# A decoder layer on eight cores: the row of running maxima gets its own buffer, its broadcast two, and small loads are laid out and paced anew

### What does this kernel compute?

```python
def mlstm_chunk(carry, inp):
    C0, n0, m0 = carry
    q, k, v, ig, lf = inp
    b = jnp.cumsum(lf, axis=-1)
    g = b + m0[..., None]
    mask = jnp.tril(jnp.ones((T, T), dtype=bool))
    dmat = jnp.where(mask, b[..., :, None] - b[..., None, :] + ig[..., None, :], -jnp.inf)
    m = jnp.maximum(g, jnp.max(dmat, axis=-1))                # running-max stabiliser per token
    inter = jnp.exp(g - m)
    qk = jnp.einsum('bhtk,bhsk->bhts', q, k) * jnp.exp(dmat - m[..., None])
    num = inter[..., None] * jnp.einsum('bhtk,bhkv->bhtv', q, C0) + jnp.einsum('bhts,bhsv->bhtv', qk, v)
    den = inter * jnp.einsum('bhtk,bhk->bht', q, n0) + jnp.sum(qk, axis=-1)
    h = num / jnp.maximum(jnp.abs(den), jnp.exp(-m))[..., None]
    ...
def block(x, ...):
    u, q, k, v, o, ig, lf = mixer_inputs(x, norm1, w_in, b_gate)
    pool_out = pool_mix(u_ext, pos, w_pool, pool_scale)
    h, mstate = run_mlstm(q, k, v, ig, lf)
    x = x + mixer_output(pool_out, h, o, head_gain, w_out, x.dtype)
    x = x + channel_mixer(x, norm2, w_up, w_down)    # (relu(rmsnorm(x) w_up))**2 w_down
```

### Which lines change?

The row of maxima moves from the `rows` tile into a tile `tt` with a key of its own. The broadcast target `interB` becomes two buffers, and so two DMA semaphores. The product with a mask on GpSimd becomes an `affine_select` in place. Scans no longer read a row of zeros. Gate weights and sample normalisers come as one [128, 128] array, gains as [128, 20], gate biases and sample maxima as [4, 18], prepared on the host; matrix states, w_pool and several outputs are laid out with the partition first. The loads of x for tiles 2, 3 and 4 wait until the weight block wkv0, wuq0 or wout0 has landed. The planner's priorities and its estimate of DMA latency change too.

```diff
-PRE, FRONT, MID, TAIL, POOLP, OGP = -20, -20, -70, 60, 0, 20
+PRE, FRONT, MID, TAIL, POOLP, OGP = -100, 20, 60, 90, 40, 0
...
-                o.end = b + 1.5
+                o.end = b + (5.0 if r == self.HW_BUSY else 2.3 if q == 'hw' else 1.5)
...
-        rows = [sb("rows%d" % i, [4, 6, 128]) for i in range(2)]
+        rows = [sb("rows%d" % i, [4, 5, 128]) for i in range(2)]
+        tt = [sb("tt%d" % i, [4, 128]) for i in range(2)]
-        Dt = sb("Dt", [128, 4, 128]); interB = sb("interB", [128, 4, 128])
+        Dt = sb("Dt", [128, 4, 128]); interBs = [sb("interB%d" % i, [128, 4, 128]) for i in range(2)]
...
-        DMA(0, 'act', gst[0:8, :], norm1.rearrange("(k p) -> k p", p=128), [], ['gst'], 'g1', 4e3)
-        DMA(0, 'act', gst[8:16, :], norm2.rearrange("(k p) -> k p", p=128), [], ['gst2'], 'g2', 4e3)
-        DMA(0, 'act', gst[16:20, :], pool_scale.rearrange("(k p) -> k p", p=128), [], ['gst3'], 'g3', 2e3)
-        DMA(0, 'act', gates_f[:], w_in.rearrange("(k p) c -> p k c", p=128)[:, :, 2560:2568], [], ['gates_f'], 'gf', 200e3)
+        DMA(0, 'sp', earl[:], early[:, :], [], ['earl'], 'earl', 64e3)
+        DMA(0, 'sp', gvec[:], gcols[:, :], [], ['gvec'], 'gvec', 10e3)
+        DMA(0, 'sp', rowc[:], rowin[:, :], [], ['rowc'], 'rowc', 1e3)
...
-        P(6, [tr(B[bS][:, 480:500], gst[:, :], ident_f[0:20, 0:20])], ['gst', 'gst2', 'gst3', 'ident_f'], [bk(bS)], 0.3)
-        V(6, vcp(gvec[:], B[bS][:, 480:500]), [bk(bS)], ['gvec'], 0.2)
...
+        XAFTER = {2: ['wkv0'], 3: ['wuq0'], 4: ['wout0']}
...
-            DMA(100 * pos - 150, 'sp', xt[s][:], xp[128 * i:128 * i + 128, :], [], ['xt%d' % s], 'x%d' % s, 512e3)
+            DMA(100 * pos - 150, 'sp', xt[s][:], xp[128 * i:128 * i + 128, :], XAFTER.get(pos, []), ['xt%d' % s], 'x%d' % s, 512e3)
...
-            lsig(pr, rw, rk, b, 128)
+            mr = tt[s2]; mk = 'tt%d' % s2
+            lsig(pr, rw, rk, mr, mk, b, 128)
...
-            V(pr, vts(rw[:, MR, :], rw[:, MM, :], Mc, ALU.subtract), [rk, pk], [rk], 0.27)
-            DMA(pr, 'sp', mrd[i].rearrange("(h t) -> h t", h=4), rw[:, MR, :], [rk], ['mrd%d' % i], 'mrw%d' % s2, 2e3)
+            V(pr, vts(mr[:, :], rw[:, MM, :], Mc, ALU.subtract), [rk, pk], [mk], 0.27)
+            DMA(pr, 'sp', mrd[i].rearrange("(h t) -> h t", h=4), mr[:, :], [mk], ['mrd%d' % i], 'mrw%d' % s2, 2e3)
             V(pr, vts(r_[0:4, :], rw[:, AA, :], Mc, ALU.subtract), [rk, pk], [ak_], 0.27)
-            V(pr, vts(rw[:, WS, :], r_[0:4, :], rw[:, MR, 127:128], ALU.subtract), [rk, ak_], [rk], 0.27)
+            V(pr, vts(rw[:, WS, :], r_[0:4, :], mr[:, 127:128], ALU.subtract), [rk, mk, ak_], [rk], 0.27)
...
-            DMA(pr, 'sp', interB[:].rearrange("p h t -> p (h t)"), mrd[i].partition_broadcast(128), ['mrd%d' % i], ['interB'], 'mrr', 256e3)
+            interB = interBs[s2]; ibk = 'interB%d' % s2
+            DMA(pr, 'sp', interB[:].rearrange("p h t -> p (h t)"), mrd[i].partition_broadcast(128), ['mrd%d' % i], [ibk], 'mrr%d' % s2, 256e3)
...
-            G(pr, gtt(Dt[:], Dt[:], maskC[:].unsqueeze(1).to_broadcast([128, 4, 128]), ALU.mult), ['Dt', 'maskC'], ['Dt'], cG(512))
-            V(pr, vtt(qs[:], qT[s2][:], interB[:], ALU.mult), [qk_, 'interB'], ['qs'], cV(512))
+            asel(pr, Dt[:], [[0, 4], [1, 128]], ALU.is_ge, 0, -1, 'Dt', cG(512))
+            V(pr, vtt(qs[:], qT[s2][:], interB[:], ALU.mult), [qk_, ibk], ['qs'], cV(512))
...
-        sCv = sC.rearrange("j h k v -> k (j h) v")
-        Csv = C_s.rearrange("j h k v -> k (j h) v")
+        sCv = sC
+        Csv = C_s
```

More of the change, by code:

```diff
@@ L365, in build @@
     xp = din("xp", [SEQ, D]); xs = din("xs", [64, D]); meta = din("meta", [16, D])
[L366 to L370, removed]
+    spool = din("spool", [16, 15, 512]); sC = din("sC", [128, 64, 128])
+    early = din("early", [128, 128]); gcols = din("gcols", [128, 20]); rowin = din("rowin", [4, 18])
+    w_in = din("w_in", [D, INC])
+    w_pool = din("w_pool", [128, 4, 128])
+    head_gain = din("head_gain", [512]); w_out = din("w_out", [D, D])
     w_up = din("w_up", [D, DFF]); w_down = din("w_down", [DFF, D]); norm_f = din("norm_f", [D])
     yp = dout("yp", [SEQ, D]); ys = dout("ys", [64, D])
-    pool_p = dout("pool_p", [15, 512]); C_p = dout("C_p", [4, 128, 128]); n_p = dout("n_p", [4, 128])
+    pool_p = dout("pool_p", [15, 512]); C_p = dout("C_p", [128, 4, 128]); n_p = dout("n_p", [4, 128])
     m_p = dout("m_p", [1, 4])
-    pool_s = dout("pool_s", [16, 15, 512]); C_s = dout("C_s", [16, 4, 128, 128])
-    n_s = dout("n_s", [16, 4, 128]); m_s = dout("m_s", [16, 4])
+    pool_s = dout("pool_s", [16, 15, 512]); C_s = dout("C_s", [128, 64, 128])
+    n_s = dout("n_s", [64, 128]); m_s = dout("m_s", [4, 16])
     x2d = nc.dram_tensor("x2d", [NT * 128, D], F32, kind="Internal").ap()
@@ L481, in build @@
         gcol1 = gvec[:, 0:8]; gcol2 = gvec[:, 8:16]; pscol = gvec[:, 16:20]
-        bi_col = sb("bi_col", [4, 1]); bf_col = sb("bf_col", [4, 1])
+        rowc = sb("rowc", [4, 18])
+        m0r = rowc[:, 0:16]; bi_col = rowc[:, 16:17]; bf_col = rowc[:, 17:18]
         NX = 4
@@ L513, in build @@
         mixh = sb("mixh", [128, 512], BF16)
-        hj = sb("hj", [128, 128], BF16)
         numS = sb("numS", [128, 4, 129])
@@ L523, in build @@
         colS = sb("colS", [80, 24])
[L524 to L527, removed]
+        decr = sb("decr", [4, 16]); msr = sb("msr", [4, 16]); mpr = sb("mpr", [4, 1])
         mix_end = base[0]
@@ L543, in build @@
         wps = sb("wps", [128, 4, 128], at=t_off["xn2T1"][0] + 2048)
-        gates_f = sb("gates_f", [128, 8, 8], at=a0 + 7168)
+        earl = sb("earl", [128, 128], at=a0 + 7168)
+        gates_f = earl[:, 0:64].rearrange("p (k c) -> p k c", c=8); n0f = earl[:, 64:128]
+        n1s = sb("n1s", [128, 4, 16], at=a0 + 7680)
         bank = pl.newbank
@@ L553, in build @@
         pl.split('xt0', 'xt0m')
[L554 to L557, removed]
         pl.place('wog', *pl.span['wo'])
@@ L607, in build @@
             memset(9, vt[i][:, :, 128:130], 1.0, 'vt%d' % i, 0.2)
-        memset(9, maskC[:], 1.0, 'maskC', 0.3)
-        asel(9, maskC[:], [[1, 128]], ALU.is_ge, 0, -1, 'maskC', 0.4)
         for g, w in enumerate(WIN):
@@ L624, in build @@
             G(20, gtt(ap, ap, ident_f[0:64, 0:64], ALU.subtract), ['bandu', 'ident_f'], ['bandu'], 0.3)
[L626 to L630, removed]
+        DMA(20, 'sp', wps[:], w_pool[:, :, :], ['wkv1'], ['wps'], 'wps', 256e3)
         G(20, lambda: nc.gpsimd.tensor_copy(out=w_pool_sb[:], in_=wps[:]), ['wps'], ['w_pool_sb'], 1.0)
@@ L635, in build @@
         DMA(2000, 'sp', pool_s[:, 0:11, :], spool[:, 4:15, :], ['wup31'], ['o_pool_s'], 'pool_s', 360e3)
-        bS = bank('T')
-        P(6, [tr(B[bS][:, 480:500], gst[:, :], ident_f[0:20, 0:20])], ['gst', 'gst2', 'gst3', 'ident_f'], [bk(bS)], 0.3)
-        V(6, vcp(gvec[:], B[bS][:, 480:500]), [bk(bS)], ['gvec'], 0.2)
-        V(1, vcp(wo3[:, :, 512:516], gates_f[:, :, 0:4]), ['gates_f', 'wog'], ['wog'], 0.2)
-        V(1, vcp(wo3[:, :, 544:548], gates_f[:, :, 4:8]), ['gates_f', 'wog'], ['wog'], 0.2)
+        V(1, vcp(wo3[:, :, 512:516], gates_f[:, :, 0:4]), ['earl', 'wog'], ['wog'], 0.2)
+        V(1, vcp(wo3[:, :, 544:548], gates_f[:, :, 4:8]), ['earl', 'wog'], ['wog'], 0.2)
         for h2 in range(2):
@@ L653, in build @@
                     [], ['wup%d%d' % (blk, h2)], 'Lwup%d%d' % (blk, h2), 2048e3)
-        XF, TT, LF, FF, AA, MM = range(6)
-        MR, WS, MNEG = TT, LF, XF
+        XF, LF, FF, AA, MM = range(5)
+        WS, MNEG = LF, XF
         def rstd(pr, stt, key, c, n):
@@ L692, in gates, with lsig, scan @@
             return b
[L694 to L702, removed]
+        def lsig(pr, rw, rk, mr, mk, b, n):
+            V(pr, vts(rw[:, XF, 0:n], B[b][32:36, 0:n], bf_col, ALU.add), [bk(b), 'rowc'], [rk], 0.33)
+            V(pr, vstt(mr[:, 0:n], rw[:, XF, 0:n], -1.0, rw[:, XF, 0:n], ALU.mult, ALU.max), [rk], [mk], 0.28)
+            A(pr, act(mr[:, 0:n], mr[:, 0:n], AF.Exp, scale=-1.0), [mk], [mk], 0.3)
+            A(pr, act(mr[:, 0:n], mr[:, 0:n], AF.Ln, bias=1.0), [mk], [mk], 0.3)
+            V(pr, vstt(rw[:, LF, 0:n], rw[:, XF, 0:n], 0.0, mr[:, 0:n], ALU.min, ALU.subtract), [rk, mk], [rk], 0.28)
+        def scan(out, d, init, op0, op1):
+            return lambda: nc.vector.tensor_tensor_scan(out=out, data0=d, data1=d, initial=init, op0=op0, op1=op1)
+        XAFTER = {2: ['wkv0'], 3: ['wuq0'], 4: ['wout0']}
         def xload(pos):
@@ L718, in front_sp @@
             b = gates(pr, X, xk, n)
-            lsig(pr, rw, rk, b, n)
-            V(pr, scan(rw[:, FF, 64:80], rw[:, LF, 64:80], zeros4[:, 0:16], 0.0, ALU.add), [rk, 'zeros4'], [rk], 0.3)
+            mr = tt[0]; mk = 'tt0'
+            lsig(pr, rw, rk, mr, mk, b, n)
+            V(pr, scan(rw[:, FF, 64:80], rw[:, LF, 64:80], 0.0, ALU.add, ALU.min), [rk], [rk], 0.3)
             r3 = lambda r: rw[:, r, 0:64].rearrange("h (j t) -> h j t", t=4)
-            lf3, F3, A3, M3, MR3 = r3(LF), r3(FF), r3(AA), r3(MM), r3(MR)
```

(78 more changed lines are left out.)

15 lines of the change are left out of this document (3 added, 12 removed).

### What does the profiler show before the change?

The page is one execution under the profiler, slowest core; times in us unless marked ns, Lnnn a source line. Parts: engine busy times, 40 slices in busy tenths (PEclk is TensorE's granted clock), DMA queues, the critical chain, the costliest instruction groups (busy, mean ns, idle before and its releaser), DMA issues.

```text
span 869.6 us, 16652 instructions; the slowest of 8 cores (854.2 to 869.6 us)
## 1 busy us (share of the span) xinstructions
PE 775.0 (89%) x6669; PEld 533.9 (61%) x6669; DVE 442.0 (51%) x954; ACT 366.8 (42%) x867; POOL 174.7 (20%) x239
## 2 busy tenths in 40 slices
PE   0539776799999999999999997899899999999996
PEld 0427563578678987787787776758474444444442
DVE  0412767668775678687676864442132434331212
ACT  3502455676856468667567643333120101010101
POOL 8202433134215103243031241000000101000000
PEclk9866998799999999999999999899899999999999
DMA  9999994352342214311312349979455666654411
GB/s 183 120 139 173 150 181 69 66 146 52 90 124 61 81 61 121 94 62 62 121 34 92 110 92 198 177 217 213 101 185 193 210 192 208 188 160 155 168 51 48
DMA packets 64843, 111.87 MB, mean 129 GB/s; under 512 B 12807, under 2 KB 31967, under 8 KB 62702
## 3 DMA queue, kind: packets, MB, share of 16 engines
q1 hardware_dynamic: 23394, 67.48, 24.2%
q0 software_dynamic: 21104, 26.22, 22.6%
q10 hardware_dynamic: 20268, 17.12, 6.4%
HBM read 97.72 MB, written 39.65 MB: 158 GB/s over the span
## 4 chain that ended last, share of the span: by engine, by line
PE 59%; DMA 18%; DVE 11%; ACT 5%; issue 4%; POOL 2%; SPq 0%; POOLq 0%; ACTq 0%; DVEq 0%
PE B L427 57%; DMA wkv<-w_in 4%; DMA mrd<-rows 4%; DMA aTd<-ast 3%; DMA interB<-mrd 3%; PE B L430 2%; DMA xdn<-w_down 2%; DVE ast L433 2%; DMA wdn<-w_down 2%; ACT Dt L424 1%; DVE zt L436 1%; DVE Cf L436 1%; DVE mixh L436 1%; DMA pool_p<-upt 1%; DVE Pt L433 1%
## 5 line engine op out<-in xcount | busy, mean ns | idle before, releaser
L427 PE MATMUL B<-xn2T,wup 128*128 128x256 bf16 (+1 forms) x2304 | 253.0, 268 | 11.1 <-ACT rr L424 6.5
L427 PEld LDWEIGHTS B<-xn2T,wup 128*128 128x128 bf16 x2304 | 206.7, 99 | 37.7 <-ACT rr L424 7.0
L427 PE MATMUL B<-wdn,aTl 128*128 128x512 bf16 (+1 forms) x952 | 214.3, 382 | 4.1 <-DMA xdn<-w_down 4.1
L427 PEld LDWEIGHTS B<-wdn,aTl 128*128 128x128 bf16 (+1 forms) x952 | 93.5, 99 | 115.9 <-DMA xdn<-w_down 4.6
L433 DVE TENSOR_TENSOR xt<-xt,B 128x512 f32<-128x512 f32 (+1 forms) x68 | 46.5, 684 | 176.8 <-PE B L427 176.4
L433 DVE TENSOR_TENSOR ast<-rr 128x512 bf16<-128x512 f32 x132 | 104.0, 789 | 61.3 <-ACT rr L424 37.0
L424 ACT ACTIVATE rr<-B 128x512 f32<-128x512 f32 x132 | 78.2, 593 | 108.5 <-PE B L427 59.6
L424 ACT ACTIVATE junk<-xt 128x1024 bf16<-128x1024 f32 (+1 forms) x17 | 18.0, 1057 | 196.7 <-DVE xt L433 196.7
L427 PE MATMUL B<-w_out_sb,mixT 128*128 128x512 bf16 (+1 forms) x272 | 65.3, 390 | 4.7 <-ACT mixT L424 4.7
L427 PE MATMUL B<-xnT,wuq 128*128 128x128 bf16 (+2 forms) x1088 | 66.0, 220 | 0.5 <-ACT vt L424 0.5
L427 PEld LDWEIGHTS B<-xnT,wuq 128*128 128x128 bf16 x1088 | 62.2, 100 | 3.7 <-ACT vt L424 1.2
(11 more groups left out here) (201 smaller groups left out, 905.5 us busy)
## 6 DMA issues: line engine op xcount, KB each, us to landing
aTd<-ast SPq DMA_DIRECT2D x32, 512.0 KB, 4.0
aTl<-aTd SPq DMA_DIRECT2D x16, 1024.0 KB, 5.5
xt<-xp SPq DMA_DIRECT2D x16, 512.0 KB, 4.2
wup<-w_up POOLq DMA_DIRECT2D x8, 1024.0 KB, 43.0
x2d<-xt SPq DMA_DIRECT2D x16, 512.0 KB, 2.7
xt<-x2d SPq DMA_DIRECT2D x16, 512.0 KB, 3.7
yp<-xt ACTq DMA_DIRECT2D x16, 512.0 KB, 3.0
wdn<-w_down POOLq DMA_DIRECT2D x7, 1024.0 KB, 16.8
```

The source lines that it names most:

```text
L427: return lambda: nc.tensor.matmul(out, lhsT=lhsT, rhs=rhs, start=start, stop=stop)
```

### How fast was the old version?

| | |
|---|---|
| time, median of 3 runs | 870.46 us |
| profiled execution: its time / span of its slowest core | 870.69 / 869.6 us |
| busy, TensorE / VectorE / ScalarE / GpSimd | 775.0 / 442.0 / 366.8 / 174.7 us |
| DMA moved, packets | 111.87 MB, 64843 packets, 12807 of them under 512 B |
| chain that ended last, by engine | PE 59%, DMA 18%, DVE 11%, ACT 5%, issue 4%, POOL 2% |
| of the chain: mrd<-rows, interB<-mrd, wkv<-w_in | 4%, 3%, 4% |

### What did the forecast say?

Up to 150 us a chain of weights' arrival and the maxima row's DRAM trip was taken to bound, then TensorE. Terms 13 + 7 + 3 + 2, or 25 us, of 870, less a little, gave 846 us, between 832 and 861.

### Did it help?

The edit saved 4.9% of the run time.

The kernel takes 829.18 us (median) where before takes 870.35 us measured beside it: ratio 0.9513, 95% interval 0.9486 to 0.954. That is 4.9% faster. All ratios leave disturbed runs out, and each is against the kernel before on the same chip.

The account below looks back on a forecast made before the run.

Parts of the forecast that it names:

- hardly any: From about 152 us on TensorE is nearly always busy, so the change was said to bring almost nothing there.
- Where it acts: Gain only in the first 150 us; afterwards TensorE, busy 141.92 of 148 us, needs less or faster work.
- The store's wait: First 150 us: own buffer takes three VectorE waits, 31 us, off the chain; 13 us sure, 7 from later stores.
- The weights' arrival: Early queue: paced x loads leave it to the weights, so wkv comes some 3 us sooner.
- Small inputs and outputs: Small inputs in few packets and one transposition less: 2 us; outputs had no term.
- The way to the other side: ScalarE takes over the wait, standing at the exponentials for the broadcast; only some 10 us stay won, 860 us.
- The select as a replacement of equal length: On GpSimd the select replaces a product of about equal length: gain nothing.

### Why the prediction had the direction right and the size wrong

The main cause of the 41 us: TensorE stands still 32 us less. Its idle time falls by 21.7 us (64.0 to 42.3, means over six cores) in the first 152 us, where the kernel waited for weight blocks and for small transfers, and by 12.8 us (to 0.0) between 500 and 700 us, where the second half of the MLP begins; in between it grows by 3 us. The other 9 us are busy time: the products take less of it, at a higher granted clock (on one core 0.84 before and 0.90 after up to 152 us, 0.96 and 1.00 between 500 and 700 us).

Two repairs bring 17 us (6 to 27) on the kernel before with its order kept: the row of maxima no longer holds VectorE until its store has landed, and the store of the sample maxima no longer stops the transfers. The idle time at 500 to 700 us goes with the order in which each engine works: it is 0.0 to 0.7 us in the three kernels measured that have the order of the kernel after, and 12.5 to 21.3 us in the seven that have another. With the planner's old estimate of DMA latency put back the kernel after loses 27 us, without the pacing of the x loads 17 us, both with a new order; with the row under the shared key again, order kept, it loses 17 us. These losses sum to more than the gain, so the parts lean on each other and cannot be handed out as shares.

The step that failed: the forecast of 846 us took its gain of 25 us from the first 150 us alone, put what comes behind at "hardly any", and had no term for the order. For the first part its sum comes near what was measured (21.7 us of idle time and some of the 9 us of busy time), but by luck, since its terms were wrong one by one.

- **Where it acts: half right.** The forecast said that only the first 150 us could give anything, since TensorE was busy for 141.92 of the next 148 us. That one stretch was taken for all that follows. Between 500 and 700 us the same core worked 186.37 of 200 us, and with the change 199.84: the 12.8 us won there had no term.
- **The planner's numbers: not in the sum at all.** They move no work and take none away, and putting back the latency estimate alone costs 27 us (18 to 35): 5.5 us more idle time up to 152 us, with ScalarE standing 9.5 us in one piece for a broadcast, and 20.1 us between 500 and 700 us, where the slowest core stands 12.5 us for one tile. That a plan has no stop there may be an accident of the plan: the new numbers without the pacing gave another order, and that stands 14.0 us there. Why one order has the stop and the other not stays open.
- **The store's wait: the mechanism right, its price wrong.** The forecast counted 20 us for it (13 for the first tile, 7 for later ones), because three such waits stood on the chain with 31 us. With the row's own key alone the wait was gone, and 4.4 us were won: TensorE then stood up to 19.9 us for the next weight block, and the single broadcast buffer held the first broadcast until the sample tile had read it, so that the first exponentials came 5 us earlier and not 13. In the kernel after the same wait costs 17 us. A length on the chain was read as a price, with no look at what arrives next.
- **The weights' arrival: mis-sized.** The forecast gave the pacing 3 us. The first product with wkv came 6.9 us earlier (39.9 to 33.0 us, means of the cores), that with wuq 20.4 us (71.4 to 51.0 us). Without the pacing both come about 6 us later; the 16.5 us that the kernel then loses are not the pacing's alone, for the engines then work in another order.
- **Small inputs and outputs: the output was not looked at.** 2 us were counted for fewer packets on the way in, which were not tried alone; without the pacing, but with the new inputs, the first wkv product came 0.7 us earlier than in the kernel before. What counted went out: 64 numbers stored in 4-byte pieces, after which a core moved 42 GB/s for 12 us. Storing them as four rows, and nothing else, brought 9.7 us (1 to 18). Its sign was there before the forecast: the page showed the transfers 90% or more busy in each of the first four slices of 21.7 us, at 183, 120, 139 and 173 GB/s.
- **The way to the other side** (ScalarE taking over the wait for the broadcast, 860 us) did not come: its waits for the broadcast up to 160 us fell from 7.9 to 3.5 us. With the row's wait and the scattered store repaired on the old order it did show, 10.2 us.
- **The select as a replacement of equal length: wrong, without weight in the sum.** One takes 0.65 us where the product took 1.77 us (medians). What it is worth was not tried alone, nor was the second broadcast buffer.

No run takes the clock apart from the idle time: the mean granted clock of the slowest core rose from 0.955 to 0.974.

### What carries over to other kernels?

The length of a wait on the chain was no price: 31 us on the chain were worth 4.4 us when the wait went alone, and 17 us in the finished kernel. Ask which arrival or which buffer would end the next wait. One early mark is no measure either when the order of work changes: add up the idle time of the busiest engine stretch by stretch, to the end. In a stretch that is bound by transfers, look at the bytes moved beside the busy share: slices that are busy throughout, at 120 and 139 GB/s beside 183 and 173, hid a stop of some 12 us, and the suspect may be the smallest transfer, issued a few us earlier. Where a planner fixes the order at build time, its estimate of a transfer's latency changes the whole order, so a run planned anew tests the order as well as the edit.
